# An encoder layer on 8 cores: memory keys, weight stores and the attention's order moved

**Profiler page.** The page is one execution under the profiler, slowest core; times in us unless marked ns, Lnnn a source line. Parts: engine busy times, 40 slices in busy tenths (PEclk is TensorE's granted clock), DMA queues, the critical chain, the costliest instruction groups (busy, mean ns, idle before and its releaser), DMA issues.

```text
span 2784.7 us, 33782 instructions; the slowest of 8 cores (2754.0 to 2784.7 us)
## 1 busy us (share of the span) xinstructions
PE 2495.9 (90%) x11776; PEld 1104.0 (40%) x11776; DVE 986.7 (35%) x1312; ACT 1101.2 (40%) x1553; POOL 81.0 (3%) x143
## 2 busy tenths in 40 slices
PE   5689989999999999588879989979999879899888
PEld 2234444444444444232334433334433334333344
DVE  3123232433434243522442443342523432533422
ACT  2113131323223242278532279322399222497211
POOL 1100000000000000001000000000000000000000
PEclk8878999999999999899999999989999989999999
DMA  9857858474445543279433310224300324200331
GB/s 204 143 137 158 149 149 179 149 174 147 114 164 124 151 131 108 95 106 124 111 121 121 128 47 8 95 91 151 110 20 10 119 102 131 87 8 31 114 129 53
DMA packets 79651, 312.87 MB, mean 112 GB/s; under 512 B 9152, under 2 KB 15552, under 8 KB 72256
## 3 DMA queue, kind: packets, MB, share of 16 engines
q1 hardware_dynamic: 65776, 238.22, 25.0%
q0 software_dynamic: 13712, 72.49, 18.0%
HBM read 350.65 MB, written 55.57 MB: 146 GB/s over the span
## 4 chain that ended last, share of the span: by engine, by line
PE 71%; DMA 11%; DVE 7%; ACT 6%; issue 3%; SPq 0%; DVEq 0%; POOL 0%; ACTq 0%; POOLq 0%
PE pa L1240 30%; PE pb L1252 13%; PE pa L1391 4%; ACT mx L833 4%; PE pb L1439 3%; PE pa L1393 3%; PE pb L1409 3%; PE pb L1411 3%; PE pa L1439 2%; DMA sg<-tbuf 2%; DMA wun<-wu 2%; DMA x1s<-xr 2%; PE pb L1442 2%; DMA wd<-wd 1%; DMA gpost<-rows 1%
## 5 line engine op out<-in xcount | busy, mean ns | idle before, releaser
L1240 PE MATMUL pa<-hT,wun 128*128 128x512 bf16 x4096 | 919.5, 387 | 53.1 <-DMA wun<-wu 31.2
L1240 PEld LDWEIGHTS pa<-hT,wun 128*128 128x128 bf16 x4096 | 404.8, 99 | 554.3 <-issue 127.0
L833 ACT ACTIVATE mx<-pa 128x1024 bf16<-128x1024 f32 x528 | 507.0, 1021 | 32.2 <-PE pa L1393 30.5
L1252 PE MATMUL pb<-wd,AT 128*128 128x512 bf16 x2112 | 480.3, 389 | 3.5 <-DMA wd<-wd 3.5
L708 ACT ACTIVATE sg<-pa 128x512 f32<-128x512 f32 x264 | 157.2, 597 | 684.7 <-PE pa L1240 684.4
L897 DVE TENSOR_TENSOR AT<-sg,pa 128x512 bf16<-128x512 f32 x264 | 181.0, 687 | 686.0 <-ACT sg L708 685.4
L1252 PEld LDWEIGHTS pb<-wd,AT 128*128 128x128 bf16 x2112 | 209.4, 100 | 257.7 <-issue 39.6
L1391 PE MATMUL pa<-AT,KT 128*128 128x512 bf16 x512 | 196.9, 385 | 9.7 <-ACT mx L833 9.4
L679 ACT ACTIVATE junk<-pb 128x1024 bf16<-128x1024 f32 x64 | 65.4, 1022 | 351.3 <-PE pb L1252 288.7
L1409 PE MATMUL pb<-mx,VA 128*128 128x512 bf16 x512 | 195.8, 382 | 7.5 <-DVE tbuf L1132 5.9
L1393 PE MATMUL pa<-AT,KT 128*128 128x512 bf16 x512 | 197.2, 385 | 0.0
(11 more groups left out here) (153 smaller groups left out, 1912.5 us busy)
## 6 DMA issues: line engine op xcount, KB each, us to landing
wun<-wg1h SPq DMA_DIRECT2D x62, 512.0 KB, 4.7
wun<-wu1h SPq DMA_DIRECT2D x62, 512.0 KB, 4.7
wun<-bgh SPq DMA_DIRECT2D x24, 1024.0 KB, 5.1
wun<-wg2h SPq DMA_DIRECT2D x44, 512.0 KB, 4.7
wun<-wu2h SPq DMA_DIRECT2D x44, 512.0 KB, 5.5
xr<-xin SPq DMA_DIRECT2D x32, 512.0 KB, 4.8
wun<-wg POOLq DMA_DIRECT2D x26, 512.0 KB, 10.7
wun<-wu POOLq DMA_DIRECT2D x26, 512.0 KB, 13.0
```

Of the source, the lines that this page charges most:

```text
L833: e.activation(out=mx[:, i % 3, :], in_=flat(bank("qk", tb, i)), func=AF.Exp, scale=SC_A if kind == "h" else SC_M).then_inc(s["exp"], T.up ...
L1240: i = e.matmul(p[:, a, :], lhsT=weights(key, 8)[:, k, c * 128:(c + 1) * 128], rhs=hT[:, k, :], start=(k == 0), stop=(k == 7))
L1252: i = e.matmul(p[:, a, :], lhsT=AT[:, j, b * 128:(b + 1) * 128], rhs=wd[:, j, a * 512:(a + 1) * 512], start=(j == 0), stop=(j == NJ - 1))
```

**Old kernel.**

| what | before |
|---|---|
| profiled execution | 2786.23 us |
| its span, slowest core | 2784.7 us |
| spans of the 8 cores | 2754.0 to 2784.7 us |
| TensorE / VectorE / ScalarE busy | 2495.9 / 986.7 / 1101.2 us |
| mean TensorE clock granted, slowest core | 0.944 |
| exp (L833), x528, mean | 1021 ns |
| stretch 1640:1680, inside the second attention | TensorE 39.80, ScalarE 39.56 us busy |
| stretch 0:40 / 40:80 / 80:120 / 120:160 | TensorE 13.29 / 30.16 / 24.01 / 34.10 us busy |
| stretch 1160:1200, ahead of the first attention | TensorE 16.15 us busy |

**Reference program.**

```python
def swiglu(h, w_gate, w_up, w_down):
    return (jax.nn.silu(h @ w_gate) * (h @ w_up)) @ w_down
...
    # x (4, 4096, 1024), mem (4, 256, 1024), D_FF = 2816
        x = x + 0.5 * rmsnorm(swiglu(rmsnorm(x, ffn1_pre), w_gate1, w_up1, w_down1), ffn1_post)
        h = rmsnorm(x, mix_pre)
        q, k, v, gu, gv, qm = split(h @ w_in)          # 512, 128, 128, 512, 512, 512
        q, k = rope(rmsnorm(q)), rope(rmsnorm(k))      # 8 query heads, 2 key heads of 64
        br_attn = attention(q, k, v) @ w_proj_attn     # every query sees all 4096 keys
        br_gmlp = spatial_gate(gelu(gu), gelu(gv)) @ w_proj_gmlp
        km, vm = split(rmsnorm(mem, mem_norm) @ w_mem_kv)
        br_mem = attention(qm, km, vm) @ w_proj_mem    # 4 heads of 128, 256 memory tokens
        gates = sigmoid(h @ w_branch_gate + b)         # 3 x 1024
        x = x + rmsnorm((gates[0] * br_attn + gates[1] * br_gmlp + gates[2] * br_mem) @ w_out)
        x = x + 0.5 * rmsnorm(swiglu(rmsnorm(x, ffn2_pre), w_gate2, w_up2, w_down2), ffn2_post)
```

**Change tried.** The memory tokens' keys and values move from tile 0 to tile 4 (`MEM_TILE`). The stores of cast weight pairs move one tile on, so that every pair is loaded with a cast in one tile more. The scaling of `gpost[0]` moves behind the first tile's products. The second output weight is loaded as two single units. The last keys are made ahead of query 3. In the attention the four memory steps come first, with buffers of their own for their results, all head pairs are summed in pb 1, and the scores take pb 0 as a third buffer from step 6 on.

```diff
+MEM_TILE = 4
...
-STEPS = [st for g in range(4) for st in [("m", g, 0, 1)] + [("h", g, kb, 32) for kb in range(32)]]
+STEPS = [("m", g, 0, 1) for g in range(4)] + [("h", g, kb, 32) for g in range(4) for kb in range(32)]
...
 def in_gate(t, j):
...
+    if t != MEM_TILE or j <= 10:
+        return {2: kv_fills(t - 1)[:1], 5: kv_fills(t - 1)[1:2], 10: kv_fills(t - 1)[2:]}.get(j, []) if t else []
...
-    return {3: tr, 9: mk[:2], 10: mk[2:], 11: mv}.get(j, [])
+    return {12: tr, 14: mk[:2], 15: mk[2:], 17: mv}.get(j, [])
...
-        fill(("pv", tb, kind, g), "pb", ("ot", tb, g) if kind == "h" else ("mcp", tb, g), (2 * g + (kind == "h")) % 2)
+        fill(("pv", tb, kind, g), "pb", ("ot", tb, g) if kind == "h" else ("mcp", tb, g), 1 if kind == "h" else g % 2)
...
-            free = [("pa", 0), ("pa", 1)]
+            free = [("pa", 0), ("pa", 1)] + ([("pb", 0)] if i >= 6 else [])
...
-            if t == 0 and jj == 5:
+            if t == MEM_TILE and jj == 7:
                 load(("mkv", 0), 2, ("mk", 3))
                 load(("mkv", 1), 2, ("mv", 1))
             pair(t, jj)
...
         load(("wo", tb, 0), 2, ("wo", tb, 3))
-        load(("wo", tb, 1), 2, ("wo", tb, 3))
+        load(("wo", tb, 1), 1, ("wo", tb, 3))
+        load(("wo", tb, 2), 1, ("wo", tb, 3))
...
 def stored_in(key):
-    return key[2] // 3 if key[0] in ("wg", "wu") and key[1] < NA else 0
+    return 1 + key[2] // 3 if key[0] in ("wg", "wu") and key[1] < NA else 0
...
             for g in range(4):
                 load_x(g)
-            for b in range(2):
-                e.dma_start(out=tbuf[b][:, :], in_=mem[b * 128:(b + 1) * 128, :]
-                            ).then_inc(s[f"mem{b}"], T.up(f"mem{b}", by=16))
...
             for t in range(NA):
                 for jj in range(3, NJ // 2):
+                    if t == MEM_TILE and jj == 3:
+                        for b in range(2):
+                            e.wait_ge(s["xres"], T.at("xres", "dn", t - 1, 2 + b))
+                            e.dma_start(out=tbuf[b][:, :], in_=mem[b * 128:(b + 1) * 128, :]
+                                        ).then_inc(s[f"mem{b}"], T.up(f"mem{b}", by=16))
                     first_half(t, jj)
...
                 if tb == 0:
-                    e.wait_ge(s["qs"], T.at("qs", tb, 3))
                     keys_sq(NA - 1)
+                    head_sqrt(("k", NA - 1), 8, 32)
...
-            e.wait_ge(s["gp0"], T.at("gp0", 0))
-            e.tensor_scalar(out=gpost[0][:, :], in0=gpost[0][:, :], scalar1=0.5, scalar2=None, op0=ALU.mult
-                            ).then_inc(s["gph"], T.up("gph", 0))
-            e.wait_ge(s["gph"], T.at("gph", 0))
             for t in range(NA):
                 g_next = 0 if t + 1 < NA else 8
                 glu(t, in_glu(t))
+                if t == 0:
+                    e.wait_ge(s["gp0"], T.at("gp0", 0))
+                    e.tensor_scalar(out=gpost[0][:, :], in0=gpost[0][:, :], scalar1=0.5, scalar2=None, op0=ALU.mult
+                                    ).then_inc(s["gph"], T.up("gph", 0))
+                    e.wait_ge(s["gph"], T.at("gph", 0))
...
-                query(tb, 3)
                 if tb == 0:
-                    e.wait_ge(s["qs"], T.at("qs", tb, 3))
+                    e.wait_ge(s["qs"], T.at("qs", tb, 2))
                     values(NA - 1)
                     keys_sum(NA - 1)
                     keys_rope(NA - 1)
                     keys_scale(NA - 1)
+                query(tb, 3)
+                if tb == 0:
                     keys(NA - 1)
...
+                mo = [mbuf[:, :], tbuf[0][:, :], tbuf[1][:, :], sgp[:, :, :].rearrange("p a n -> p (a n)")]
+                for g in range(4):
+                    e.wait_ge(s["pv"], T.at("pv", tb, g))
+                    e.tensor_copy(out=mo[g], in_=flat(bank("pv", tb, "m", g))).then_inc(s["mcp"], T.up("mcp", tb, g))
+                for g in range(4):
...
                 for g in range(4):
                     x = g % 2
-                    e.wait_ge(s["pv"], T.at("pv", tb, 33 * g))
-                    if g:
-                        e.wait_ge(s["omt"], T.at("omt", tb, g - 1))
-                    e.tensor_copy(out=mbuf[:, :], in_=flat(bank("pv", tb, "m", g))).then_inc(s["mcp"], T.up("mcp", tb, g))
...
-                    e.wait_ge(s["pv"], T.at("pv", tb, 33 * g + 32))
+                    e.wait_ge(s["pv"], T.at("pv", tb, 4 + 32 * g + 31))
                     e.tensor_copy(out=tbuf[x][:, :], in_=flat(bank("pv", tb, "h", g))).then_inc(s["ot"], T.up("ot", tb, g))
...
                         if i6 == 0:
                             loaded("wo", tb, 0)
-                            loaded("wo", tb, 1)
                             e.wait_ge(s["mt"], T.at("mt", tb, 7))
...
                             for k in range(8):
+                                if i6 == 0 and a == 1 and k % 4 == 0:
+                                    loaded("wo", tb, 1 + k // 4)
```

More of the change, by code:

```diff
@@ L231, in take @@
         n += k
-    for b in range(2):
-        take(("n", "mem", b))
     for b in range(4):
@@ L246, in stat_plan @@
             take(("n", t + 1), 3)
+        if t == MEM_TILE:
+            for b in range(2):
+                take(("n", "mem", b))
         for b in range(4):
@@ L316, in build_pass @@
         tbuf = [sb(f"tbuf{i}", [128, D], F32) for i in range(2)]
-        sg = [sb(f"sg{i}", [128, 512], F32) for i in range(2)]
+        sgp = sb("sgp", [128, 2, 512], F32)
+        sg = [sgp[:, i, :] for i in range(2)]
         mbuf = sb("mbuf", [128, D], F32)
@@ L320, in build_pass @@
         gqk = sb("gqk", [128, 2, 128], F32)
-        hs = [sb(f"hs{i}", [128, 32], F32) for i in range(3)]
+        hs = [sb(f"hs{i}", [128, 40], F32) for i in range(3)]
         gpost0 = sb("gpost0", [128, D], F32)
@@ L402, in build_pass @@
             tok_names += [("x2", tb)] + ([NA + tb + 1] if tb + 1 < NB else [])
-        tok2_names = ["mem"] + [("x1", t) for t in range(NA)]
+        tok2_names = [("x1", t) for t in range(MEM_TILE)] + ["mem"] + [("x1", t) for t in range(MEM_TILE, NA)]
         def tok_slot(name, b):
@@ L478, in load_mix @@
                 if tb == 0:
-                    converted(name, i)
+                    converted(name, min(i, 1) if name == "wo" else i)
                 load((name, tb) if name in ("q", "gv", "qm", "gm") else (name, tb, i), src)
@@ L510, in first_half @@
                 for name, dst in (("wg", wg16a), ("wu", wu16a)):
-                    at_store = (name, jj // 3, jj)
-                    if t == jj // 3:
+                    at_store = (name, 1 + jj // 3, jj)
+                    if t == 1 + jj // 3:
                         store_w(at_store, dst[jj])
-                    elif t > jj // 3:
+                    elif t > 1 + jj // 3:
                         sem = f"ws{place[at_store][0]}"
@@ L530, in sp @@
             load_rope(0, 0)
-            for jj in range(3):
-                first_half(0, jj)
             for t in range(NA):
                 for jj in range(3, NJ // 2):
+                    if t == MEM_TILE and jj == 3:
+                        for b in range(2):
+                            e.wait_ge(s["xres"], T.at("xres", "dn", t - 1, 2 + b))
+                            e.dma_start(out=tbuf[b][:, :], in_=mem[b * 128:(b + 1) * 128, :]
+                                        ).then_inc(s[f"mem{b}"], T.up(f"mem{b}", by=16))
                     first_half(t, jj)
@@ L575, in sp @@
                 two_branches(tb, 4)
-                for i in range(2):
-                    load_mix(tb, "wo", i, out16[i])
+                load_mix(tb, "wo", 0, out16[0])
+                load_mix(tb, "wo", 1, out16[1][:, 0:2048])
+                load_mix(tb, "wo", 2, out16[1][:, 2048:4096])
                 for jj in range(NJ // 2):
@@ L653, in pool @@
                         load_wd(0, c)
+                    for jj in range(3):
+                        load_pair(1, jj)
                 if t:
@@ L710, in silu, with head_sqrt @@
                     behind(j)
-            def head_sqrt(key, n):
+            def head_sqrt(key, n, at=0):
                 e.wait_ge(s["hsum"], T.at("hsum", *key))
-                e.activation(out=hs[1][:, 0:n], in_=hs[0][:, 0:n], func=AF.Sqrt, bias=EPS, scale=1.0 / 64.0
+                e.activation(out=hs[1][:, at:at + n], in_=hs[0][:, at:at + n], func=AF.Sqrt, bias=EPS, scale=1.0 / 64.0
                              ).then_inc(s["hrt"], T.up("hrt", *key))
@@ L748, in behind @@
                     if t and j == 7:
-                        head_sqrt(("k", t - 1), 8)
+                        head_sqrt(("k", t - 1), 8, 32)
                     if j == 7:
                         sqrt_ahead(t + 1)
+                    if t == MEM_TILE and j in (8, 9):
+                        e.wait_ge(s[f"mem{j - 8}"], T.at(f"mem{j - 8}"))
+                        square(tbuf[j - 8][:, :], ("n", "mem", j - 8))
                 return behind
@@ L765, in act @@
                 norm_x(0, b)
-            for b in range(2):
```

(67 more changed lines are left out.)

3 lines of the change are left out of this document (removed).

**Outcome.** Faster: a run takes 0.9% less time than it did.

The changed kernel takes 2766.81 us, the median of 20 runs, against 2784.59 us for the kernel before; the ratio is 0.991 with a 95% interval of 0.9892 to 0.9928, so about 25 us are gained. The medians are over all runs, while the ratio leaves out those in which the cores of a die ran at a lower clock. The profiled execution took 2755.53 us, its spans on the 8 cores 2721.5 to 2754.0 us. As before, core 2 was the slowest, so the two traces can be laid side by side.

What follows compares the result with a forecast made beforehand. TensorE is busy 90% of the span, so only its idle stretches were taken as winnable. Terms -30 +30 +4 -8 -12 -11 +4 sum to -23 us, or 2757 us, between 2728 and 2790 us.

Steps and rivals of the forecast that it cites:

- Tile 0 30 us shorter: First FFN, tile 0, bound by transfers: four cast slabs (14 us), six stores and two memory loads (14 us) leave, about -30 us.
- Tile 4 30 us longer: First FFN, tile 4: pairs 7, 8 and 9 wait 22 us for ring units, memory matmuls take 8 us, +30 us.
- Cast loads in tiles 1 to 4 add 4 us: First FFN, tiles 1 to 4: the 22 additional cast loads may add 4 us; the chain has a 16.30 us wait on one.
- Last keys -8 us: Before the first attention: keys ahead of query 3 shorten a 19.6 us wait by an estimated 8 us.
- Output weight -12 us: Second output weight: splitting its load hides some 3 us of each of four waits, 21.0 us in all, -12 us.
- The third score buffer has little to give: Attention: ScalarE is busy 39.56 of 40 us, so a third score buffer has little to give; no term in the sum.
- the forecast's first sentence: Whole span: TensorE is busy 90% of it, so only its idle stretches can be won.
- The pairs in one buffer cost 4 us over sixteen boundaries: Attention: each head pair waits for the copy out of the one before in the same PSUM buffer, +4 us over sixteen boundaries.
- In the first attention VectorE's turn is shorter, -11 us: First attention, VectorE behind a 31.35 us copy: memory heads in front shorten its turn some 6 us, twice, -11 us.
- The slower rival: First FFN: casts in tiles 2 to 4 wait six times, tile 0 hardly shortens, near 2840 us; slower by over 2%: 0.04.

**Why the prediction was right, and where it was not.**

**What made the kernel 25 us faster.** The ratio to the kernel before is 0.991. The cause is three parts behind the first FFN; the change to the first FFN as a whole brought nothing that can be measured. With the first FFN's part alone the kernel took 1.0003 times the time before (0.9962 to 1.0044), while the stretch behind it went from 1654.2 to 1620.5 us in the changed kernel, the median of 8 cores. Of these 33.7 us, the second output weight as two transfers gives 11.4 us in the branch stages, which come between the attention and the output projection (258.6 us before, 247.2 us after, 257.6 us with this alone undone), and up to 2.9 us more in the projection itself. The last keys ahead of query 3 give 8.0 us (76.1 us ahead of the first attention before, 68.1 us after, 77.1 us with this alone undone), and the attention gives 10.7 us (584.5 us before, 573.8 us after, 583.7 us with this alone undone). The kernel's time is that of its slowest core, and shows 25 of the 33.7 us. The first FFN adds no gain: its end was 3 us later by the median of the cores in the profile. In the six profiles with exactly this first FFN (the changed kernel and five of the runs) that median lies between 1106.7 and 1116.3 us, so a difference of 3 us from the 1113.3 us before says nothing.

The first FFN holds a gain and a loss. With the memory keys and values alone put back into tile 0 it ended at 1101.3 us by the median, 15 us sooner than in the changed kernel, and the ratio to the kernel before was 0.9822 (0.9703 to 0.994, from two runs). The move to tile 4 cost more there (36.5 us on the slowest core) than it saved in tile 0 (24.9 us).

**Forecast: 2757 us, 23 us less, by terms of -30, +30, +4, -8, -12, -11 and +4.** The sum held, in part by luck: the terms for tiles 0 and 4 were both too small and cancel, and so do the errors on the third score buffer and on the attention's new order. By term:

- *Tile 0 30 us shorter: TensorE stands while a down-weight slab lands (37.23 us), and four cast slabs of 3.5 us and 4 MB of other transfers go.* It was 41 us shorter on the slowest core (222.5 to 181.3 us) and 33 us by the median. **The reason was half wrong.** The 37.23 us are the time of the transfer; TensorE waited 3.5 us for it. With the memory put back in tile 0, that tile took 206.2 us, so the memory is 24.9 us of the 41: TensorE's waits for cast loads are 29.7 us with it and 12.3 us without, and its own work is 7.1 us less. The forecast had counted that work into tile 4 but not out of tile 0. The other 16.3 us (9.1 us by the median of the cores) are hardly the stores, forecast with the memory loads at 14 us: with the stores out of tile 0 and the memory in it, the waits for cast loads are 29.7 us where they were 29.3 us. What the traces show gone is a wait behind the scaling of `gpost[0]`, a part of the change that the forecast gave no term. Before, TensorE waited 13.6 us for VectorE's first product, which stood behind this scaling and its 35.37 us load; with the scaling moved behind the product it waits 1.7 us. No run moves the scaling or the stores alone, so their shares are not shown by experiment. A slab of 512 KB took 3.6 us rather than 3.5 us of the queue (18.0% of 2784.7 us for 72.49 MB).
- *Tile 4 30 us longer, 22 us of waits as the memory weights hold four of six ring units, and 8 us of work.* It was 36.5 us longer, with waits of 22.5 us (12.3 and twice some 5 us) as forecast. What was left out is the clock: the stretch was granted 0.95 of full speed, as TensorE ran at 1.2 GHz for some us behind each wait; with the memory elsewhere it was granted 1.00. I estimate 4.5 us for it, from 5.03 us for 16 matmuls behind a wait against 3.45 us for 16 later ones.
- *Cast loads in tiles 1 to 4 add 4 us.* Tiles 1 to 3 changed by -5.5, +3.2 and +5.4 us, 3 us together (-1.4 us by the medians of the cores); tile 5 became 3 us shorter. On the slowest core the first FFN came out at -4.4 us where +4 us was forecast.
- *Last keys -8 us, off the wait for them.* 8.0 us by the median of the cores. TensorE's wait for the keys itself went from 20.2 to 16.0 us.
- *Output weight -12 us.* 11.4 us in the branch stages.
- *The third score buffer has little to give, since ScalarE is busy 39.56 of 40 us.* **This step failed.** Taking the third buffer away alone made the four attentions 23.2 us longer (597.0 against 573.8 us). The 99% were read as a limit of ScalarE's pace. But a record of an exp says how long it is under way, not how soon the next can start: before, the exps started by turns 0.92 and 0.99 us apart, 0.955 us on average, though each record was 1.02 us long. With three buffers they end 0.917 us apart with records of up to 1.39 us. With two buffers the scores for exp i+2 wait for exp i to release its PSUM, and every second step was 0.99 us instead of 0.92 us. The count of exps in a window said more than the share (2440:2480: 43 of them in 39.73 us busy before, 44 in 39.26 us after). For the same reason the forecast's first sentence fails, that only stretches where TensorE is idle can be won: TensorE showed 39.97 us busy in this window before.
- *The pairs in one buffer cost 4 us over sixteen boundaries, at which a head pair waits until the one before is copied out.* **This was far too small.** TensorE waits 22.0 us for the copy, in 12 places and not sixteen: 1.2 us at each of the nine boundaries of attentions 2 to 4, and 11.7 us at the three of the first, up to 7.0 us at one. With only two score buffers the attention's new order made attentions 2 to 4 longer by 4.0 to 5.3 us each, so I estimate 19 us for all four.
- *In the first attention VectorE's turn is shorter, -11 us.* This was too large. The first attention is 6.4 us shorter in all, of which the third buffer gives 4.4 us (154.6 us without it, 150.2 us with it). The new order alone, with two buffers, took it from 155.3 to 154.6 us, while the other three got 4.0 to 5.3 us longer by it, so I estimate some 5 us for what memory heads in front save here. Together the order was forecast to save 7 us (-11 +4), and it cost 13.3 us (597.0 against 583.7 us). This error of 20 us and the 23 us of the third buffer nearly cancel, and that is luck: some 10 us of gain are left where 7 were forecast. The copies of SBUF to SBUF that hold VectorE up stayed as long, 29.18 and 27.52 us in the chain of waits, 31.35 and 24.69 us before.
- *The slower rival, six waits of 16.30 us and no gain in tile 0, ends near 2840 us.* By the forecast's own terms it would be near 2880 us: 98 us of waits and 30 us in tile 4, less 27 us behind the first FFN. It did not come: tiles 2 and 3 grew by 3.2 and 5.4 us.

The Trainium skill, in "ScalarE: Activation LUTs", "What ACT_TABLE_LOAD costs", gives an activation with immediate scale and bias 186 ns and 0.833 ns for each element of a row, and says that back-to-back ones overlap by some 93 ns; an estimate by it for 1024 elements is 1039 ns for one and 946 ns from start to start. The trace agrees in kind: records of 1023 ns before, and starts closer than the record is long. In size the measured figures decide: 0.920 us from start to start in the shorter steps before, and 0.917 us a step in the changed kernel. The Trainium skill's "Perfetto Trace Analysis", "Optimization Strategy", says that the same gap repeating on the engine that should be saturated can mean that SBUF or PSUM for the next tile is short. Here the records of ScalarE still overlap and no idle time shows; what repeats is 0.07 us more from start to start in every second step of the kernel before, and one PSUM buffer more removed it.

**What to carry to other kernels.**

Where an engine's records overlap, its busy share can hide headroom (99% busy here, and 4% were left): count its instructions in a window, or take the distance from start to start, and compare steps with each other; an alternation of long and short steps with two buffers asks for a third. A buffer taken from one use must be paid for in another: here the new order, with all pairs summed one behind the other in one PSUM buffer, gave back more than half of what the third score buffer brought. A wait at the start of a program can have a cheap cause: here VectorE's first product stood behind a scaling whose result was needed much later, and TensorE waited 13.6 us for it; a long transfer in the chain of waits (37.23 us) cost TensorE 3.5 us. So check what the engine itself waited for before pricing a row of the chain. And work moved out of a transfer-bound tile goes to a place with ring units to spare: the memory weights, which take four units of a six-unit ring, cost 22.5 us of waits in tile 4 and 17.4 us in tile 0.

**What the runs showed of the hardware that was not expected.**

- ScalarE's exps of 128x1024 from PSUM to bf16 end 0.917 us apart where they queue up, while one that had to wait has a record of 1.02 us. The records of queued ones start 0.904 us apart, so each is 0.0125 us longer than the one before, up to 1.39 us at the end of a pair, and the group's mean rises from 1021 to about 1173 ns although the work goes faster.
- The same first FFN ends, by the median core, between 1106.7 and 1116.3 us in six profiles, and within one profile the cores differ by up to 27 us (1099.5 to 1126.9 us). The stretch behind it agrees among the cores to 10 us (1618.4 to 1628.3 us in the changed kernel).
